# Spreading per-token factors over the partitions: transposes of repeated columns in place of products with the identity

**Trace summary.** The page is one execution under the profiler, slowest core; times in us unless marked ns, Lnnn a source line. Parts: engine busy times, 40 slices in busy tenths (PEclk is TensorE's granted clock), DMA queues, the critical chain, the costliest instruction groups (busy, mean ns, idle before and its releaser), DMA issues.

```text
span 2224.4 us, 30049 instructions
## 1 busy us (share of the span) xinstructions
PE 2087.9 (94%) x11530; PEld 1654.5 (74%) x11530; DVE 1040.3 (47%) x1723; ACT 891.2 (40%) x1645; POOL 755.4 (34%) x446
## 2 busy tenths in 40 slices
PE   5999999999999999998889999998998889999997
PEld 4888655788666667986667888886986677888886
DVE  3520887422466632388337344333127625625253
ACT  4322666423566643535433222234127633322222
POOL 1331122343000153330344444453445453444443
PEclk9999999999999999799899999999999999999999
DMA  7221333132000012220122333332321132333332
GB/s 284 67 65 57 108 96 96 48 104 67 19 1 1 1 58 76 58 85 20 53 70 86 104 95 95 95 95 76 94 87 39 28 96 60 102 96 98 100 92 69
DMA packets 255890, 169.17 MB, mean 76 GB/s; under 512 B 5776, under 2 KB 247159, under 8 KB 254599
## 3 DMA queue, kind: packets, MB, share of 16 engines
q1 hardware_dynamic: 252512, 158.55, 24.0%
q0 software_dynamic: 2192, 8.45, 1.2%
q10 hardware_dynamic: 1047, 0.26, 0.1%
HBM read 165.10 MB, written 2.14 MB: 75 GB/s over the span
## 4 chain that ended last, share of the span: by engine, by line
PE 82%; DVE 8%; issue 4%; ACT 3%; POOL 1%; DMA 0%; ACTq 0%; DVEq 0%; POOLq 0%
PE ps L365 21%; PE ps L366 20%; PE ps L367 20%; PE ps L543 6%; PE ps L651 5%; PE ps L615 3%; PE ps L594 1%; DVE MX L556 1%; DVE PT L633 1%; POOL WL L1481 1%; PE ps L516 1%; DVE NB L553 1%; PE ps L987 1%; ACT PB L568 1%; PE ps L1086 1%
## 5 line engine op out<-in xcount | busy, mean ns | idle before, releaser
L1481 POOL TENSOR_TENSOR WL<-raww,WH 128x1024 fp32r<-128x1024 f32 (+2 forms) x247 | 581.8, 2360 | 894.2 <-ACT WH L317 882.7
L365 PE MATMUL ps<-HH,WH 128*128 128x512 f32 (+1 forms) x1368 | 526.0, 384 | 29.1 <-DVE HL L486 17.0
L366 PE MATMUL ps<-HL,WH 128*128 128x512 f32 (+1 forms) x1368 | 520.7, 381 | 0.0
L367 PE MATMUL ps<-HH,WL 128*128 128x512 f32 (+1 forms) x1368 | 519.7, 380 | 0.0
L317 ACT ACTIVATE WH<-raww 128x1024 fp32r<-128x1024 f32 (+2 forms) x247 | 254.2, 1035 | 327.7 <-PE ps L367 327.6
L365 PEld LDWEIGHTS ps<-HH,WH 128*128 128x128 f32 x1368 | 260.9, 191 | 88.8 <-issue 29.9
L367 PEld LDWEIGHTS ps<-HH,WL 128*128 128x128 f32 x1368 | 260.4, 190 | 49.3
L366 PEld LDWEIGHTS ps<-HL,WH 128*128 128x128 f32 x1368 | 261.0, 191 | 46.6
L568 ACT ACTIVATE PB<-ps,NB 128x256 f32<-128x256 f32 (+5 forms) x256 | 167.8, 656 | 101.8 <-DVE NB L557 51.9
L615 PE MATMUL ps<-ident,PB 128*128 128x128 f32 x952 | 154.5, 278 | 11.6 <-DVE PT L633 7.1
L651 PE MATMUL ps<-PT,ARENA 128*64 128x512 f32 (+3 forms) x688 | 132.8, 493 | 11.2 <-ACT PT L635 7.8
(11 more groups left out here) (330 smaller groups left out, 3392.0 us busy)
## 6 DMA issues: line engine op xcount, KB each, us to landing
raww<-in_ffn_w_up SPq DMA_DIRECT2D x88, 512.0 KB, 3.8
raww<-in_ada_w SPq DMA_DIRECT2D x32, 512.0 KB, 3.6
raww<-in_ffn_w_down SPq DMA_DIRECT2D x32, 448.0 KB, 3.7
raww<-in_odd_w_in SPq DMA_DIRECT2D x24, 512.0 KB, 3.7
raww<-in_even_w_in SPq DMA_DIRECT2D x21, 512.0 KB, 3.7
raww<-in_a_w_in SPq DMA_DIRECT2D x20, 512.0 KB, 3.8
raww<-in_ffn_w_down SPq DMA_DIRECT2D x16, 512.0 KB, 3.8
ADA<-in_ada_w SPq DMA_DIRECT2D x6, 1024.0 KB, 16.9
```

Of the source, the lines that this page charges most:

```text
L365: nc.tensor.matmul(out, lh, rh, start=start and k == ks[0], stop=False)
L366: nc.tensor.matmul(out, lh, rl, start=False, stop=False)
L367: ins = nc.tensor.matmul(out, ll, rh, start=False, stop=stop and k == ks[-1])
L1481: nc.gpsimd.tensor_tensor(lo, raw_slot(k), hi.bitcast(F32), ALU.subtract).then_inc(*split_lo.mark(k))
```

**Old kernel.**

| | before |
|---|---|
| time, median of three | 2225.83 us |
| span of the profiled execution | 2224.4 us |
| TensorE matmul busy (PE) | 2087.9 us, 94% |
| VectorE busy (DVE) | 1040.3 us, 47% |
| ScalarE busy (ACT) | 891.2 us, 40% |
| GpSimd busy (POOL) | 755.4 us, 34% |
| chain of waits that ended last: PE, DVE, issue, ACT | 82%, 8%, 4%, 3% |
| 230 to 500 us (attention A and what follows): PE, DVE busy | 253.29 us, 167.34 us of 270 |

**Computes.**

```python
p = jax.nn.softmax(jnp.concatenate([s_loc, s_ctx, sink], axis=-1), axis=-1).astype(dt)
...
    o = jnp.einsum('bhgqj,bjhd->bqhgd', p.astype(v.dtype), v_c)
...
def rmsnorm(x, g):
    xf = x.astype(jnp.float32)
    y = xf * lax.rsqrt(jnp.mean(xf * xf, axis=-1, keepdims=True) + EPS)
    return (y * g.astype(jnp.float32)).astype(x.dtype)
```

**Change tried.** The reciprocal now reads every sum repeated 64 times and writes a tile `RB` of up to 512 columns, for two heads and up to four blocks. TensorE transposes each 128 columns of it in one instruction, where it made one product for each head and block. `norm_spread` transposes the repeated column directly. VectorE waits for the spread before last ahead of writing `RB`.

```diff
-        RCP = sb("RCP", [P, 4, 4])
+        RB = sb("RB", [P, 4 * P])
...
                 for i in range(n):
-                    ins = nc.tensor.matmul(ps[:, b, i * P:(i + 1) * P], STAT[:, 1, a + i:a + i + 1].to_broadcast([P, P]),
-                                           ident[:, :], start=True, stop=True)
+                    ins = nc.tensor.transpose(ps[:, b, i * P:(i + 1) * P],
+                                              STAT[:, 1, a + i:a + i + 1].to_broadcast([P, P]), ident[:, :])
...
-            nc.vector.reciprocal(RCP[:, a:a + 2, 0:nq], SUM[:, a:a + 2, 0:nq]).then_inc(*rcp_made.mark(A["name"], r))
+            if r >= 2:
+                dve.wait_ge(*spread_made[A["name"], r - 2])
+            sums = SUM[:, a:a + 2, 0:nq].rearrange("p h (i o) -> p i h o", o=1).to_broadcast([P, nq, 2, HD])
+            nc.vector.reciprocal(RB[:, 0:nq * P].rearrange("p (i h d) -> p i h d", h=2, d=HD), sums)\
+                .then_inc(*rcp_made.mark(A["name"], r))
...
             for i in range(A["jobs"][r]["nq"]):
-                for h in (r - 1, r):
-                    p0 = HD * (h % 2)
-                    ins = nc.tensor.matmul(ps[p0:p0 + HD, b, i * P:(i + 1) * P],
-                                           RCP[:, h % 4, i:i + 1].to_broadcast([P, HD]), ident[:, :],
-                                           start=True, stop=True)
+                ins = nc.tensor.transpose(ps[:, b, i * P:(i + 1) * P], RB[:, i * P:(i + 1) * P], ident[:, :])
```

**Effect.** Run time went up by 3.0%.

The kernel became slower: 2293.40 us (median of four runs, 2290.58 to 2296.19) beside 2226.95 us before on the same chip. The ratio is 1.0299, with a 95% interval of 1.0284 to 1.0315: 66 us, or 3.0%. The span of the profiled execution is 2294.3 us.

What follows compares the result with a forecast made beforehand. TensorE was taken to bound the kernel, busy for 94% of the span. Full spreads losing 22 us, less 4 gained in B and 7 in the norms, gave +11 us, about 2237 us, range 2207 to 2256.

Steps and rivals of the forecast that it cites:

- TensorE's gain: Transposes in place of products: 18.5 us saved in the attentions' spreads, 6 to 9 us in the norms.
- The length of the reciprocal: On VectorE: an estimated 2.7 us for 512 elements, about 1.4 for 256, some 80 us of added work.
- The strongest rival: Reciprocal of 512 takes 0.7 us, slack hides it: about 2201 us; faster by over 0.2% had chance 0.28.
- B gains 4 us: Attention B, where VectorE idles up to 3 us a step: eight full spreads gain 0.5 us each.
- A loses 8 us, E 4 us, O 10 us: Full spreads lose after TensorE's gain: A 8 times 1 us, E 4 times 1, O 8 times 1.3, together about 22.
- slack of 1.9 us: Around a spread of A: reciprocal ended at 358.40, its products began at 360.32.
- smaller spreads: The 8 smaller spreads of the attentions were to come out even.

**Why the prediction was wrong.**

The spread is the step in which TensorE lays the factors of two heads along the free axis; A, B, E and O are the four attentions. The main cause of the measured outcome: VectorE's reciprocal over 512 columns takes 3.35 us where the one over 8 took 0.2, and TensorE, whose attentions run in lockstep with VectorE, waits for it and for the work behind it. The wide reciprocal alone, with the products with the identity kept, made the kernel 73 us slower. The transposes alone, with the narrow reciprocal kept and the first head's factor left out, made it 17 us faster. With the reciprocal narrow and its result repeated by a copy the kernel took 2212.89 us, against 2293.40 for the change.

The direction was right (slower by over 0.2%), and so was the kind of mechanism, a longer reciprocal for which TensorE waits. The place of the worst wait (B), a second cost behind the waits (the clock) and the size were not: 2237 us was predicted, with a range up to 2256, and 2293.40 was measured, 66 us above before in place of 11. Step by step:

- **TensorE's gain**, forecast at 18.5 us for the attention's spreads and 6 to 9 us for the norms: with the transposes alone the busy time of the attention's spreads fell by 14.8 us (37.1 to 22.3), that of the norms' by 9.4 (19.6 to 10.2), and the kernel gained 17 us in place of some 25. The term for the attention was too large because four transposes were put at 0.42 us. That is the time of their operand loads; in the changed kernel they held TensorE for 0.56 us (379.67 to 380.23), where the products had held it for 1.00. Put on top of the wide reciprocal, the transposes brought only some 7 us.
- **The length of the reciprocal**, forecast at 2.7 us from a slope of 5 ns an element: it was 3.35 us for 512 elements and 1.75 for 256, which is 6.2 ns an element. The slope was taken from two points, 179 ns at 4 and 198 at 8, that are too close together. The reciprocals took 101 us more, not 80. The strongest rival, a reciprocal of 512 elements in 0.7 us and a time of 2201 us, fell with this; the kernel that comes near its condition, with 0.85 us on average for a narrow reciprocal and a wide copy, did hide its VectorE work (2.1 us of idle time ahead of the spreads in all), but took 2212.89 us, as the gain was smaller. The Trainium skill, VectorE: DVE Perf Modes, section "First, the fixed hardware budget", describes the reciprocal as an iterated division with a repeat count of 8. The trace agrees in that an element costs far more than in a copy, which took 0.52 ns for each further one (294 ns for 256 and 427 for 512). By the 0.96 GHz that the same page gives, 6.2 ns are an estimated 6 cycles, and the measurement decides the size.
- **B gains 4 us.** This is the step that failed worst: B lost 30.8 us, more than any other attention. The prediction looked at VectorE's average idle time in B (up to 3 us a step) and not at what the spread waits for. It writes into a PSUM bank that VectorE must first empty, and that copy stands behind the reciprocal and the next maximum. TensorE idled 18.0 us ahead of B's spreads for it, in six waits of 2.84 to 3.16 us. The sign was there before: loads of the spread's operand had already waited for that copy 6 times, 4.4 us in all, and in one instance the copy ended only 0.36 us before TensorE was through with the product ahead. So B had nearly no slack at this point. Of its 30.8 us, 20.1 are idle time of TensorE and 10.6 busy time. With the narrow reciprocal and the copy, where TensorE does the same work in B (1014 matmul records, and 1013 after the change), it was busy 188.2 us at a mean granted clock of 1.00, and after the change 202.2 us at 0.93.
- **A loses 8 us, E 4 us, O 10 us.** A lost 25.7 and E 11.2; O, with 8.6, came out about as forecast, with 8.2 us in six waits for the reciprocal. In A one spread's slack of 1.9 us was read rightly: a reciprocal 3.15 us longer than before leaves 1.25 us to wait, and in the spread around 379 us TensorE waited 1.19. But that is the shortest wait of A's eight full spreads; the longest is 2.28 us. Of the smaller spreads, forecast to come out even, five waited 0.3 us each. In E three spreads waited 2.4 to 2.9 us. What was left out is that the delay is paid again behind it. The next transposes waited another 1.26 us for a copy that had queued behind the reciprocal, two splits and a maximum. The spread moved one step later shows the same from the other side: the wait ahead of it fell from 51.3 to 8.2 us and the time by only about 9 us.
- **The clock** was in no term of the sum. The mean granted clock fell from 0.971 to 0.957. Against the kernel with the transposes alone, the changed one has a span 85 us longer (2294.3 and 2209.2): 57 us more TensorE idle time (198.8 and 141.6) and 28 us more busy time (2095.5 and 2067.6) for the same number of matmuls. The busy time grew as the mean clock fell: 2067.6 us times 0.970 / 0.957 is an estimated 2095.7. Stretches point the same way, such as the one in B where the same 19 matmul records took 4.68 us at 0.64 in place of 3.06 at full speed. That the 28 us are mostly the lower clock is inferred from this; it was not isolated by a run.

Over the four attentions together, from first to last scores, TensorE's idle time rose from 45.9 to 107.9 us and its busy time from 503.6 to 517.9, with 340 matmul records fewer. How the 66 us divide further between waits for the reciprocal itself, later waits and the clock can't be given exactly, since each feeds the next.

**What to carry to other kernels.**

Ask of a faster instruction on the bound engine what its operand now costs on the others: here 22 us of TensorE time were bought with 101 us of VectorE time, in bursts longer than the slack. Do the slow operation on the few distinct values and repeat them afterwards by a cheap one, or by the broadcast read of TensorE's operand, as the products of the kernel before do. And judge slack by the first thing that the waiting instruction needs, its buffer included, not by the average idle time of the engine that makes it.

**What the hardware showed unexpectedly.**

**Idle time seems to be paid twice.** TensorE's waits of up to 3.2 us in attention B went with a fall of its mean granted clock there from 1.00 to 0.93, so that over the whole kernel an engine with 438 fewer matmul records was busy 7.6 us longer.

**A copy on VectorE met GpSimd.** In the kernel with the narrow reciprocal, the copy that repeats its results took 427 ns for 512 columns in most cases, 0.83 ns an element, but up to 2.47 us in others and mostly 1.15 us in attention O. One of the slower ones, in the timeline of that kernel:

```profile
1735.93 1.28 POOL L1456 TENSOR_TENSOR o_bl<-ARENA,o_bh 128x512 fp32r<-128x512 f32 x1
1736.76 0.73 DVE L589 COPY RB<-RCP 128x512 f32<-128x512 f32 x1
```

GpSimd's instruction ends at 1737.21 and the copy at 1737.49, 0.28 us later. The other seven that began inside a GpSimd TENSOR_TENSOR ended 0.28 or 0.29 us after it too (1710.52 after 1710.23, 1682.20 after 1681.92; the one of 2.47 us at 794.62 after 794.33). The 28 other copies met no GpSimd instruction, and none took over 0.43 us. It looks as if the copy mostly waited for GpSimd's instruction to end. The Trainium skill, Advanced Engine Details and Errata, section "Mode Summary", says that GpSimd shares VectorE's second SBUF port and that two-port instructions of VectorE and it block each other; the pattern agrees, but no run here isolates it.
